# Weights in order of use, S5 inputs regrouped through DRAM, and squares totalled by one broadcasting product

### Which function is being tuned?

```python
proj = rmsnorm(h, p["norm_mix"]) @ p["w_in"]
z, xbc, dt_raw, u = jnp.split(proj, [...], axis=-1)      # u: S5 inputs, 512 channels
...
y = y.reshape(bsz, L, SSD_W) * jax.nn.silu(z.astype(f32))
y = rmsnorm(y, p["ssd_norm"])                            # the SSD norm
...
for e in range(N_EXPERTS):                               # 32
    hid = jax.nn.silu(t @ p["w_gate"][e]) * (t @ p["w_up"][e])
    out = out + (hid @ p["w_down"][e]) * combine[:, e:e + 1]
```

### What does the change do?

There are four parts. (1) At the begin, x comes in four pieces instead of two, the first columns of `w_in` lie contiguous and come in two halves over ScalarE's queue, TensorE multiplies ones with ones seven times before the data, waits for each piece separately, and takes `u` tile 2 ahead of the first total of squares and tile 3 ahead of the second; VectorE adds the squares of the first half earlier. (2) The S5 inputs are regrouped by one store to DRAM and 32 loads, all on SyncE's queue, in place of 64 copies within SBUF from two queues. (3) The SSD norm adds its squares over the four channel tiles on VectorE, totals and spreads them by one product with ones (in two pieces, 512 and 64 tokens), takes the root on ScalarE and the reciprocal on all 576 columns. (4) Expert 5 takes set 0 after expert 0; expert 31 takes it after expert 5 and is loaded last; sets 1 to 4 serve experts 6 to 30. TensorE's program then has experts 0 to 6 written out, a loop of six turns with experts 7 to 10 written in it, and expert 31.

```diff
+FRONT = 7
...
     add("u", "dve", 0, 0)
     add("u", "dve", 1, 0)
+    add("u", "dve", 2, 0)
     add("xss", "act", 0)
-    add("u", "dve", 2, 0)
+    add("u", "dve", 3, 0)
     add("xss", "act", 1)
-    add("u", "dve", 3, 0)
     for m in range(4):
...
-    add("ssq", "dve")
+    add("ssq", "act", 0)
+    add("ssq", "act", 1)
     add("k_mem", "act", 2, 0)
     add("k_mem", "act", 2, 1)
-    add("rbc", "dve", 0)
-    add("rbc", "dve", 1)
...
-        def regroup_u(eng, k):
-
-            for g in range(8):
-                eng.dma_start(U[GC * k:GC * (k + 1), g::8, :], uT[GC * g:GC * (g + 1), :, 7 - k, :]).then_inc(U_ready, 16)
+        def regroup_u(eng):
+
+            eng.dma_start(u_dram[:, :], act_b[:, 4 * T:KD * T]).then_inc(u_stored, 16)
+            eng.wait_ge(u_stored, 16)
+            parts = u_dram.rearrange("(g c) (i s j) -> s c i g j", g=8, i=4, s=Q8)
+            for k in range(Q8):
+                for i in range(4):
+                    eng.dma_start(U[GC * k:GC * (k + 1), 8 * i:8 * (i + 1), :], parts[7 - k, :, i]).then_inc(U_ready, 16)
...
         def set_of(n):
-            return 0 if n in (0, NE - 1) else 1 + (n - 1) % BODY
+            if n in (0, SETS, NE - 1):
+                return 0
+            return n if n < SETS else 1 + (n - SETS - 1) % BODY
 
         def load_no(n):
-            return (0 if n == 0 else 1) if set_of(n) == 0 else (n - 1) // BODY
+            if set_of(n) == 0:
+                return (0, SETS, NE - 1).index(n)
+            return 0 if n < SETS else 1 + (n - SETS - 1) // BODY
...
             def load_xT(h):
+                if h == 0:
+                    for q in range(4):
+                        src = a["xT"][0, q // 2].rearrange("p (k t) -> p k t", k=4)[:, 2 * (q % 2):2 * (q % 2) + 2, :]
+                        sp.dma_start(xT[:, 2 * q:2 * q + 2, 0:HALF], src).then_inc(xT_first[q], 16)
+                    return
                 for piece in range(2):
                     sp.dma_start(xT[:, 4 * piece:4 * piece + 4, HALF * h:HALF * (h + 1)],
                                  a["xT"][h, piece].rearrange("p (k t) -> p k t", k=4))\
                         .then_inc(xT_loaded[2 * h + piece], 16)
 
             load_xT(0)
-            first = chunks[0].rearrange("p (k n) -> p k n", k=KD)
-            sp.dma_start(slot(0)[:, :, 0:P], first[:, :, 0:P]).then_inc(u_first_loaded, 16)
-            sp.dma_start(slot(0)[:, :, P:CW], first[:, :, P:CW]).then_inc(ring_loaded[0], 16)
+            sp.dma_start(u_first[:, 1], first_chunk[:, 1]).then_inc(ring_loaded[0], 16)
...
-            for k in range(Q8 // 2):
-                regroup_u(sp, k)
+            regroup_u(sp)
...
-                reload(p, 0, NE - 1, used_by=0)
-                whole = (NE - 1 - SETS) // BODY
+                for n in range(SETS, 2 * SETS):
+                    reload(p, 0, n, used_by=n - SETS)
+                whole = (NE - 1 - 2 * SETS) // BODY
                 with sp.Fori(0, whole) as i:
-                    for n in range(SETS, SETS + BODY):
+                    for n in range(2 * SETS, 2 * SETS + BODY):
                         reload(p, i, n, used_by=n - BODY)
-                for n in range(SETS + BODY * whole, NE - 1):
+                for n in range(2 * SETS + BODY * whole, NE - 1):
                     reload(p, 0, n, used_by=n - BODY)
+                reload(p, 0, NE - 1, used_by=SETS)
...
             def gained_ready(h, k):
-                if k == 0:
-                    pe.wait_ge(gained_dve, 4 * (h + 1))
-                if k == 4:
-                    pe.wait_ge(gained_act, 4 * (h + 1))
+                if k < 4:
+                    pe.wait_ge(gained_dve, 4 * h + k + 1)
+                else:
+                    pe.wait_ge(gained_act, 4 * h + k - 3)
 
             def project_u(mt, h):
-                if (mt, h) == (0, 0):
-                    pe.wait_ge(u_first_loaded, 16)
-                else:
+                if (mt, h) != (0, 0):
                     wait_chunk(pe, CH_U + mt // 2)
                 ps = claim("u", mt, h)
                 for k in range(KD):
+                    if (mt, h) == (0, 0) and k % 4 == 0:
+                        pe.wait_ge(u_first_loaded[k // 4], 16)
                     if mt == 0:
                         gained_ready(h, k)
-                    m = pe.matmul(ps[:, 0:HALF], slot(CH_U + mt // 2)[:, k, P * (mt % 2):P * (mt % 2 + 1)],
+                    w = u_first[:, mt, k, :] if mt < 2 else slot(CH_U + 1)[:, k, P * (mt - 2):P * (mt - 1)]
+                    m = pe.matmul(ps[:, 0:HALF], w,
                                   gained[h][:, k, :], start=(k == 0), stop=(k == KD - 1))
                 m.then_inc(filled, 1)
 
+            pe.wait_ge(ones_ready, 1)
+            for _ in range(7):
+                pe.matmul(banks[7][:, 0:P], ones[:, :], ones[:, :], start=True, stop=True)
             project_u(0, 0)
             project_u(1, 0)
-            pe.wait_ge(ones_ready, 1)
+            project_u(2, 0)
             x_squares_total(0)
-            project_u(2, 0)
+            project_u(3, 0)
             x_squares_total(1)
-            project_u(3, 0)
             for mt in range(4):
...
-            ps = claim("ssq")
-            for t, (t0, L) in enumerate(TOK):
-                pe.wait_ge(squared, t + 1)
-                for i in range(4):
-                    for half in range(L // HD):
-                        m = pe.matmul(ps[HD * half:HD * (half + 1), t:t + 1],
-                                      sq[:, i, t0 + HD * half:t0 + HD * (half + 1)], ones[:, 0:1],
-                                      start=(i == 0), stop=(i == 3))
-            m.then_inc(filled, 1)
+            for half, (lo, hi) in enumerate(((0, NP), (NP, T))):
+                ps = claim("ssq", half)
+                if half == 0:
+                    pe.wait_ge(y_summed, 1)
+                pe.matmul(ps[:, 0:hi - lo], ones[:, :], sq[:, 0, lo:hi], start=True, stop=True).then_inc(filled, 1)
             keys_of_memory(2)
-            ps = claim("rbc", 0)
-            pe.wait_ge(sn_ready, 1)
-            for t, (t0, L) in enumerate(TOK):
-                if t == 4:
-                    ps = claim("rbc", 1)
-                m = pe.matmul(ps[:, L * (t % 4):L * (t % 4 + 1)], sstat[0:L, 3, t:t + 1].to_broadcast([L, P]),
-                              ident[0:L, 0:L], start=True, stop=True)
-                if t >= 3:
-                    m.then_inc(filled, 1)
             keys_of_memory(3)
...
+                for n in range(2, FRONT):
+                    turn_x(p * (NE // 2) + n // 2, n % 2)
+                    down_rows(N0 + n - 1, n - 1, 0, p)
+                    gate_up(N0 + n, n, 0, p)
+                turns = (NE - 1 - FRONT) // BODY
                 with pe.Fori(0, turns) as i:
-                    for n in range(2, 2 + BODY):
+                    for n in range(FRONT, FRONT + BODY):
                         turn_x(p * (NE // 2) + i * (BODY // 2) + n // 2, n % 2)
-                        if n == 2:
-                            down_rows(N0 + i * BODY + 1, BODY + 1, i - 1, p)
-                        else:
-                            down_rows(N0 + i * BODY + (n - 1), n - 1, i, p)
+                        down_rows(N0 + i * BODY + (n - 1), n - 1, i, p)
                         gate_up(N0 + i * BODY + n, n, i, p)
                 hint = None if again else pe.mark_branch_hint_location()
-                for n in range(NE - 2, NE):
+                for n in range(FRONT + BODY * turns, NE):
...
+            act.dma_start(cols[:, :], a["cols"]).then_inc(cols_loaded, 16)
+            for half in range(2):
+                act.dma_start(u_first[:, 0, 4 * half:4 * half + 4, :], first_chunk[:, 0, 4 * half:4 * half + 4, :])\
+                    .then_inc(u_first_loaded[half], 16)
...
+            act.wait_ge(ones_ready, 1)
+            act.activation(stat[:, 0, 0:1], ones[:, 0:1], ACT.Exp)
+            act.wait_ge(cols_loaded, 16)
+            gain_x(0)
             act.wait_ge(small_ask, 1)
             small(s5s[:, 0, :], s5p[:, 2, :], ACT.Exp)
-            act.wait_ge(cols_loaded, 16)
-            gain_x(0)
             act.wait_ge(small_ask, 2)
             small(s5s[:, 3, :], s5s[:, 1, :], ACT.Exp)
             square_x(0)
...
+            for half, (lo, hi) in enumerate(((0, NP), (NP, T))):
+                ps = wait_filled(act, "ssq", half)
+                act.activation(y_rms[:, lo:hi], ps[:, 0:hi - lo], ACT.Sqrt, scale=1.0 / SSD_W, bias=eps_col[:, :])\
+                    .then_inc(emptied["act"], 1)
...
+            dve.wait_ge(cols_loaded, 16)
+            gain_x(0)
             dve.wait_ge(par_loaded, 16 * PAR_LOADS)
             dve.tensor_copy(s5s[:, 18, :], s5p[:, 2, :]).then_inc(small_ask, 1)
-            dve.wait_ge(cols_loaded, 16)
-            gain_x(0)
...
+            sum_squares(0)
...
+            dve.wait_ge(squared, NT)
+            link(tt(sq[:, 0:2], sq[:, 0:2], sq[:, 2:4], ALU.add))
```

(79 more changed lines are left out.)

### What did one profiled run look like?

The page is one execution under the profiler, slowest core; times in us unless marked ns, Lnnn a source line. Parts: engine busy times, 40 slices in busy tenths (PEclk is TensorE's granted clock), DMA queues, the critical chain, the costliest instruction groups (busy, mean ns, idle before and its releaser), DMA issues.

```text
span 833.6 us, 21384 instructions
## 1 busy us (share of the span) xinstructions
PE 795.0 (95%) x9014; PEld 648.3 (78%) x9014; DVE 472.9 (57%) x1100; ACT 205.2 (25%) x459; POOL 105.6 (13%) x170
## 2 busy tenths in 40 slices
PE   4999999999999999999999999699999999999996
PEld 3778877877888888777888888587778878788762
DVE  5999987327541133401221443766677777777748
ACT  5103225334221000112221321132222222222214
POOL 1000100013120000000000000122222323223200
PEclk9999999999999999999999999789999999999999
DMA  9531361121213920241011252599999999999956
GB/s 324 225 84 32 49 211 50 52 68 62 90 51 122 377 94 1 77 177 50 1 51 51 76 182 97 219 354 407 391 398 400 405 386 398 393 390 399 371 169 241
DMA packets 43653, 166.29 MB, mean 199 GB/s; under 512 B 16336, under 2 KB 21328, under 8 KB 26768
## 3 DMA queue, kind: packets, MB, share of 16 engines
q1 hardware_dynamic: 32912, 150.36, 48.0%
q0 software_dynamic: 6144, 9.45, 3.4%
q10 hardware_dynamic: 4544, 5.73, 2.0%
HBM read 156.80 MB, written 17.88 MB: 210 GB/s over the span
## 4 chain that ended last, share of the span: by engine, by line
PE 84%; DMA 7%; DVE 5%; ACT 2%; issue 2%; SPq 0%; POOLq 0%; DVEq 0%; ACTq 0%
PE bank L919 18%; PE bank L1403 15%; PE bank L1207 13%; PE bank L1419 9%; PE bank L900 4%; PE bank L1128 4%; DMA weight_ring<-in_w_up 3%; PE bank L1118 3%; PE bank L951 3%; PE bank L1274 2%; PE bank L1068 2%; PE bank L1194 2%; PE bank L1247 2%; DMA region_g<-expert_rows 1%; DMA ffn_rows<-row_stage 1%
## 5 line engine op out<-in xcount | busy, mean ns | idle before, releaser
L919 PE MATMUL bank<-act_a,weight_ring 128*128 128x288 f32 x640 | 157.3, 406 | 0.5 <-ACT act_a L1502 0.5
L2385 DVE STREAM_TRANSPOSE region_t<-region_r 32x128 f32<-32x128 f32 x372 | 151.4, 407 | 6.8 <-DMA region_r<-ffn_rows,gather_now 0.6
L919 PEld LDWEIGHTS bank<-act_a,weight_ring 128*128 128x128 f32 x640 | 120.9, 190 | 33.3 <-ACT act_a L1502 0.6
L1207 PE MATMUL bank<-weight_ring,act_b 128*128 128x256 f32 x512 | 111.8, 379 | 0.0
L1207 PEld LDWEIGHTS bank<-weight_ring,act_b 128*128 128x128 f32 x512 | 96.8, 190 | 13.0
L1839 DVE TENSOR_TENSOR region_u<-region_u,bank 128x512 f32<-128x512 f32 (+1 forms) x30 | 20.3, 685 | 87.7 <-PE bank L1207 69.4
L1403 PE MATMUL bank<-region_t,weight_ring 128*64 128x80 f32 x1536 | 56.8, 233 | 1.7 <-issue 1.5
L1403 PEld LDWEIGHTS bank<-region_t,weight_ring 128*64 128x64 f32 x1536 | 54.5, 139 | 5.0 <-issue 4.7
L2347 DVE TENSOR_REDUCE score_max<-bank 128x2 f32<-128x512 f32 (+1 forms) x10 | 6.4, 637 | 65.3 <-PE bank L1247 61.5
L1403 PEld LDWEIGHTS bank<-region_t,region_g 128*64 128x64 f32 x1024 | 36.7, 138 | 4.8 <-issue 4.8
L1403 PE MATMUL bank<-region_t,region_g 128*64 128x80 f32 x1024 | 38.8, 234 | 1.3 <-issue 1.3
(11 more groups left out here) (370 smaller groups left out, 1194.6 us busy)
## 6 DMA issues: line engine op xcount, KB each, us to landing
weight_ring<-in_w_chunks SPq DMA_DIRECT2D x28, 1024.0 KB, 7.8
weight_ring<-in_w_up SPq DMA_DIRECT2D x17, 1024.0 KB, 11.7
weight_ring<-in_w_down SPq DMA_DIRECT2D x10, 1024.0 KB, 11.2
region_g<-in_w_up SPq DMA_DIRECT2D x8, 1024.0 KB
region_g<-in_w_gate SPq DMA_DIRECT2D x8, 1024.0 KB, 10.5
conv_io<-in_w_gate SPq DMA_DIRECT2D x8, 1024.0 KB, 11.3
conv_io<-in_w_down SPq DMA_DIRECT2D x8, 1024.0 KB
weight_ring<-in_w_gate SPq DMA_DIRECT2D x7, 1024.0 KB, 8.9
```

The source lines that it names most:

```text
L919: m = pe.matmul(ps[:, 0:HALF], slot(c)[:, k, P * (mt % 2):P * (mt % 2 + 1)], x[:, k, HALF * h:HALF * (h + 1)], start=(k == 0), stop=(k == ...
L1207: m = pe.matmul(ps[0:L, CW * cc:CW * (cc + 1)], x[:, k, t0:t0 + L], slot(c)[:, k, :], start=(k == 0), stop=(k == KD - 1))
L2385: m = dve.transpose(xgT[b][DB * part:DB * (part + 1), 0:4, DB * blk:DB * (blk + 1)], xg[b][DB * blk:DB * (blk + 1), CW * part:CW * (part + 1)]
```

### What were the times without the change?

| what | value |
|---|---|
| time, median of 3 runs | 835.45 us (833.12 to 837.8) |
| profiled execution: its time, and its span | 835.4 us, 833.6 us |
| TensorE busy | 795.0 us, 95% of the span |
| VectorE, ScalarE busy | 472.9 us (57%), 205.2 us (25%) |
| chain that ended last: TensorE, DMA, VectorE | 84%, 7%, 5% |
| DMA, over the whole span | 166.29 MB, mean 199 GB/s |
| DMA, slices 27 to 38 of 40 (about 542 to 792 us) | 371 to 407 GB/s, busy share 9 tenths or more |
| DMA queues of instructions | 53 packets, 0.74 MB |

### What was predicted before the run?

TensorE was taken to bound the kernel, busy for 95% of the span. Terms -3.5 - 2.5 + 6.5 = +0.5 us on 835.45 us; leaning lower, as straight code may fetch ahead better, gave 834 us, range 826 to 842 us.

### What happened to the run time?

The edit saved 0.65% of the run time.

The kernel after the change takes 831.56 us (median of 19 runs, 828.59 to 837.67) against 837.01 us of the kernel before beside it: a ratio of 0.9935 with a 95% interval of 0.9921 to 0.9948, so 4.4 to 6.6 us faster. The profiled execution has a span of 828.7 us (833.6 before). TensorE is busy for 792.7 us, 96% of it.

What follows compares the result with a forecast made beforehand.

Steps and rivals of the forecast that it cites:

- TensorE sets the time: Whole kernel: TensorE is busy for 95% of the span, so each pause removed from or added to its order counts.
- The begin: Start of kernel: 2.02 us pause goes, first product some 1 to 3 us earlier, chunk 1 perhaps awaited; 3.5 us saved.
- The regrouping through DRAM: S5 inputs: it has the whole z projection to hide behind and should cost nothing.
- The SSD norm: SSD norm: 2.42 us of small and 1.25 us of spreading products become two, about 1.1 us; 2.5 us saved.
- Order of use buys slack and no time: Expert stage: only expert 30 is short of weights, a pause of 0.2 us; load order buys slack rather than time.
- The fresh code: Expert stage: nine experts run fresh code instead of four, instructions fetched late beside weight loads; 5 x 1.3 = 6.5 us added.
- -3.5 - 2.5 + 6.5: Whole kernel: begin saves 3.5 us, SSD norm saves 2.5 us, fresh expert code adds 6.5 us; sum +0.5 us.
- the case called likeliest: Whole kernel: time within 0.5% of before, chance 0.42; faster by over 0.5% had 0.34, slower 0.24.
- The way to the slower side: Whole kernel: pauses at full price, begin gains nothing as chunk 1 sets its pace; 839.5 us; slower by over 0.5%: 0.24.

### Why was the prediction right about the direction and wrong about the price of the code?

The main cause of the gain: the new begin and the new SSD norm shorten TensorE's order of work, and the rest of the change, loads in order of use with more code written out, gives nothing that the runs can tell from zero. With that rest undone the kernel took 0.9926 of the time before (interval 0.9908 to 0.9943); the whole change has 0.9935 (0.9921 to 0.9948).

- Right: TensorE sets the time. It is busy for 95% of the span before and 96% after, and what went from its order of work came off the end.
- The begin, forecast at 3.5 us: right in kind, too large. The pause of 2.02 us ahead of the total of squares is gone and the first product of x starts at 6.12 us instead of 8.97 us, so that the S5 input products run 4.4 us ahead, with a wait of 0.97 us for the next chunk of weights, which was foreseen. But the first S5 state products then wait 1.46 us for copies by VectorE, which had been hidden: VectorE's chain to them ran where it ran before (an operation over 2304 columns in it starts at 69.25 us, and at 69.28 us before). 2.7 us were left behind that wait in the profiled execution of the change, and 1.8 us with the new begin and the regrouping alone, which were timed 0.4 to 2.8 us faster. That VectorE's chain comes into sight when TensorE gets ahead of it was not thought of.
- The regrouping through DRAM, forecast as free: as far as shown, right. TensorE records no wait for the regrouped inputs; no run timed the regrouping without the new begin.
- The SSD norm, forecast at 2.5 us: it is worth 3.0 us, 17.88 us from the first total to the output product with the old norm and 14.89 us with the new one, both at full clock. The profiled pair shows 4.7 us, as the granted clock of the kernel before dropped to half in this place in that execution; timed alone it lies between 3.5 us faster and 0.8 us slower, and at equal mean clock 3.2 us faster.
- Order of use buys slack and no time: right. With the old order expert 30 waited about 0.2 us for weights, after the change not at all, and the expert stage (from the gate products of expert 0 to those of expert 30) took 247.5 us with the old order and code beside the new begin and norm and 248.3 us with the new, a difference within what the old code's stage varies by from program to program (245.9 to 247.5 us).
- The fresh code, forecast to cost 6.5 us, is the step that failed. The expert stage grew by 1.2 us, from 247.0 to 248.3 us. The price taken for one expert, 1.3 us, was too high: four more experts written out under the old order made the stage 3.1 us longer, 0.8 us each, and the kernel 2.5 to 5.6 us slower. And the price isn't a constant. With order of use and its code alone the stage took 251.1 us, 4.0 us more than before (the kernel was 5.4 to 8.2 us slower, in part by a lower clock ahead of the experts); in the whole change, with the same expert code lying 64 MATMUL instructions earlier, it took 248.3 us; moved on by 64 again, 253.5 us. So the same expert program costs between 1.2 and 6.5 us by what stands ahead of it, which no row of the kernel before could tell. The position of the code decides where its pauses fall, but it is not all: two programs with the expert code at one position took 251.1 and 253.5 us, though they began the stage within 0.8 us of each other. What made that difference stays open, and each of these stages is from one profiled execution.

So -3.5 - 2.5 + 6.5 should have been, by the runs, about -1.8 to -2.7, -3.0 and +1.2 us, together -3.6 to -4.5 us; measured were 4.4 to 6.6 us faster, so that up to 3 us of it may be unexplained. The sum itself came out slower by 0.5 us. The forecast of 834 us leaned the right way because it allowed for the fresh code to do better than the sum had it. It did, but not in straight code as such: with order and code alone the stage still lost 4.0 us. So the direction was in part luck, and the case called likeliest, a change of under 0.5%, did not come. The way to the slower side (full price of the code, nothing at the begin, 839.5 us) did not come.

That the pauses are fetches of code was read from their places and not tested by itself. The stage's length goes with them: they add up (without those of some 0.2 us at the begin of each turn of the loop) to 3.3 us in the kernel before, 4.4 us after the change, 6.2 us with four more experts written out, 6.5 us with order and code alone and 7.9 us with the code moved, for stages of 247.0, 248.3, 250.1, 251.1 and 253.5 us; in the three other programs with the old expert code they are 2.6 to 4.3 us, for 245.9 to 247.5 us. In the first experts of the kernel after the change they lie 126 or 127 MATMUL instructions apart (45 + 4 + 48 + 29 from the first to the second), with as many loads of weights between, and one of the two queues that the profile calls instruction fetched 43 packets with 0.70 MB, 16 KB each (38 before, 44 with four more experts written out); in the later turns of the loop these pauses are gone. The Trainium skill, "Runtime: NRT & Kernel Launch", section "Instruction fetch mechanics", says that an engine's instructions come in blocks of 16 KiB, 256 instructions, and that crossing into the next is mostly hidden. The trace agrees on the block; on hidden it differs, with single pauses of up to 1.21 us after the change, and 1.97 us with the code moved, while weight loads moved some 400 GB/s.

### What carries over to other kernels?

Where weight loads fill the DMA engines, as here, code that runs for the first time is not free: try a loop that starts early, and measure written-out turns in the whole program, since what stands ahead of them can be worth as much as the change itself. When an engine that sets the time gets ahead, look at once for the chain that was hidden just behind it. Before a difference of two profiles is explained, compare the granted clock of the same stretch in both, and set runs side by side at equal mean clock.

### What did the runs show of the hardware?

- The granted clock fell to about half for some 4 us in places that differ from one execution to the next, with the same code up to there. In the kernel before it fell at 268 us, and the same 32 instructions took 8.79 us instead of 7.10 us; with four more experts written out (the program is the same up to the experts) it did not fall there but around 500 us, and an output product took 16.64 us instead of 14.06 us. Ahead of it TensorE had run small or spaced products each time; it ran the same ones around 500 us in the kernel before without a fall. The parts measured alone carry such losses in some executions, which is one reason why they do not add up.
- While weight loads kept the DMA engines busy, instruction packets came about 6 us apart (542, 550, 556, 562, 568, 574, 580 and 586 us in the kernel after, read in steps of 2 us); in the standstill of the loads they came at 590 and 594 us. A full window of 8 us holds some 190 MATMUL instructions, so TensorE runs through 126 of them, the distance between two pauses, in about 5.3 us.
- A product of one column with a full 128x128 load of weights is not cheap: 64 such instructions at the begin of the kernel took 13.65 us, 0.21 us each; a load of 128x128 weights takes 190 ns in the mean in that run's page. The 72 of the old norm, with 64 columns of weights, took 2.42 us, 0.03 us each; that the number of columns alone makes this difference is not shown.
